# Delta rule of a hybrid S5 and gated DeltaNet layer: the first inverse factor is formed by VectorE from a transposed PSUM tile instead of copied by ScalarE

**Trace summary.** The page is one execution under the profiler, slowest core; times in us unless marked ns, Lnnn a source line. Parts: engine busy times, 40 slices in busy tenths (PEclk is TensorE's granted clock), DMA queues, the critical chain, the costliest instruction groups (busy, mean ns, idle before and its releaser), DMA issues. The chain is left out here.

```text
span 3221.5 us, 40285 instructions
## 1 busy us (share of the span) xinstructions
PE 2935.2 (91%) x14309; PEld 2458.4 (76%) x14309; DVE 2253.9 (70%) x2013; ACT 1489.4 (46%) x1379; POOL 287.1 (9%) x282
## 2 busy tenths in 40 slices
PE   3599999999998999889999959999999999999991
PEld 1478888888886788778878858888888888888881
DVE  7666566666665878324533448888889898899886
ACT  2323323332232223125321227777777777777773
POOL 0010011001110323001100000000000000000003
PEclk6799999999999999969999859999999999999995
DMA  9433344444444344355565149999999999999994
GB/s 392 190 131 147 146 156 153 153 160 146 163 150 136 104 113 112 85 211 204 209 235 196 70 182 414 405 401 396 398 395 400 402 400 394 396 398 404 402 398 171
DMA packets 150605, 814.82 MB, mean 253 GB/s; under 512 B 34176, under 2 KB 42992, under 8 KB 60176
## 3 DMA queue, kind: packets, MB, share of 16 engines
q1 hardware_dynamic: 125120, 686.25, 55.5%
q0 software_dynamic: 17904, 87.90, 7.2%
q10 hardware_dynamic: 7520, 39.85, 3.0%
HBM read 745.80 MB, written 68.13 MB: 253 GB/s over the span
## 5 line engine op out<-in xcount | busy, mean ns | idle before, releaser
L2182 DVE TENSOR_TENSOR e_w_lo<-e_w_raw,e_w_hi 128x2048 fp32r<-128x2048 f32 x435 | 985.8, 2288 | 150.0 <-ACT e_w_hi L2178 150.0
L2178 ACT ACTIVATE e_w_hi<-e_w_raw 128x2048 fp32r<-128x2048 f32 x435 | 829.0, 1918 | 320.3 <-PE e_ps L81 234.6
L79 PE MATMUL e_ps<-e_w_hi,e_x_hi 128*128 128x512 f32 x1152 | 453.3, 394 | 1.5 <-DVE e_x_lo L2276 1.5
L80 PE MATMUL e_ps<-e_w_lo,e_x_hi 128*128 128x512 f32 x1152 | 449.6, 390 | 0.0
L81 PE MATMUL e_ps<-e_w_hi,e_x_lo 128*128 128x512 f32 x1152 | 449.5, 390 | 0.0
L79 PE MATMUL g_proj<-h_hi,g_w_hi 128*128 128x512 f32 x832 | 350.9, 422 | 8.6 <-DVE g_w_lo L574 6.7
L81 PE MATMUL g_proj<-h_hi,g_w_lo 128*128 128x512 f32 x832 | 330.7, 397 | 0.0
L80 PE MATMUL g_proj<-h_lo,g_w_hi 128*128 128x512 f32 x832 | 330.1, 397 | 0.0
L79 PEld LDWEIGHTS e_ps<-e_w_hi,e_x_hi 128*128 128x128 f32 x1152 | 216.9, 188 | 52.8 <-DVE e_w_lo L2182 6.6
L81 PEld LDWEIGHTS e_ps<-e_w_hi,e_x_lo 128*128 128x128 f32 x1152 | 216.8, 188 | 45.8
L80 PEld LDWEIGHTS e_ps<-e_w_lo,e_x_hi 128*128 128x128 f32 x1152 | 217.0, 188 | 44.2
(11 more groups left out here) (453 smaller groups left out, 4777.0 us busy)
## 6 DMA issues: line engine op xcount, KB each, us to landing
e_w_raw<-in_w_experts_dram SPq DMA_DIRECT2D x435, 1024.0 KB, 7.5
g_ada_w<-in_w_mod_dram SPq DMA_DIRECT2D x64, 1024.0 KB, 4.8
g_w_raw<-in_w_in_dram SPq DMA_DIRECT2D x54, 1024.0 KB, 4.9
a_w<-in_w_ada_dram SPq DMA_DIRECT2D x32, 1024.0 KB, 7.5
mix_raw<-in_w_mix_dram SPq DMA_DIRECT2D x20, 1024.0 KB, 5.4
g_w_raw<-in_w_in_dram POOLq DMA_DIRECT2D x19, 1024.0 KB, 5.2
y_moe<-e_y ACTq DMA_DIRECT2D x18, 1024.0 KB, 8.6
mix_raw<-in_w_out_dram SPq DMA_DIRECT2D x16, 1024.0 KB, 4.8
```

The costliest lines, as they stand in the source:

```text
L79: pe.matmul(out, w_hi, a_hi, start=start, stop=False)
L80: pe.matmul(out, w_hi, a_lo, start=False, stop=False)
L2178: act.activation(w_hi[:, c % SPLIT, :], w_raw[:, c % RAW, :], ACT.Copy).then_inc(s["hi"], 1)
L2182: dve.tensor_tensor(w_lo[:, c % SPLIT, :], w_raw[:, c % RAW, :], w_hi[:, c % SPLIT, :].bitcast(F32), ALU.subtract).then_inc(s["lo"], 1)
```

**Timings so far.**

- time, median of 3 runs: 3223.97 us (3209.1 to 3225.16)
- the profiled execution's own time: 3223.05 us
- its span: 3221.5 us
- TensorE (PE) busy: 2935.2 us, 91% of the span
- VectorE (DVE) busy: 2253.9 us, 70%
- ScalarE (ACT) busy: 1489.4 us, 46%
- GpSimd (POOL) busy: 287.1 us, 9%
- ScalarE's copy `x_sb<-ps`, L512: 8 times, 597 to 599 ns each, first at 209.3 us, last at 939.1 us

**Reference program.**

```python
lmat = jnp.where(strict, jnp.einsum('bhncd,bhnsd->bhncs', k_beta, k) * decay, 0.0)
eye = jnp.eye(CHUNK, dtype=q.dtype)
t_inv = lax.linalg.triangular_solve(eye + lmat, jnp.broadcast_to(eye, lmat.shape),
                                    left_side=True, lower=True)
u = jnp.einsum('bhncs,bhnse->bhnce', t_inv, v_beta)
w = jnp.einsum('bhncs,bhnsd->bhncd', t_inv, k_beta * jnp.exp(g)[..., None])
attn = jnp.where(causal, jnp.einsum('bhncd,bhnsd->bhncs', q, k) * decay, 0.0)
```

**Change tried.** The masked product goes to a tile of its own (`vb_tok`, which is free at that time) in place of `xt_sb`. TensorE transposes this product itself, and no longer the identity minus it, so it waits for the mask (`lm1`) and not for the subtraction (`xt0`). The identity minus the transposed product is then formed by VectorE straight out of PSUM into `x_sb`, where ScalarE copied. On VectorE the product `attn` now stands ahead of the subtraction for `xt_sb`. What is computed is the same.

```diff
--- before.py
+++ after.py
@@ -507,9 +507,6 @@
                         ins = act.activation(dt_sb[:, n * CH:(n + 1) * CH], dt_sb[:, n * CH:(n + 1) * CH], ACT.Exp,
                                              bias=cols[:, NGH, n:n + 1])
                     ins.then_inc(s["dt"], 1)
-                if slot == 20:
-                    act.wait_ge(s["xt_tr"], h + 1)
-                    act.activation(x_sb[:], b[:], ACT.Copy).then_inc(s["x0"], 1)
                 if slot == 21:
                     act.wait_ge(s["evac"], h * TILES + (AHEAD + 1))
                     act.wait_ge(s["y_n"], h)
@@ -701,17 +698,23 @@
                     dve.wait_ge(s["dtb"], h + 1)
                     dve.tensor_tensor(ltb[:], ltb[:], b[:], ALU.mult).then_inc(s["lt"], 1)
                     dve.wait_ge(s["lt"], h + 1)
-                    dve.tensor_tensor(chunks(xt_sb[:]), chunks(ltb[:]),
+                    dve.tensor_tensor(chunks(vb_tok[:]), chunks(ltb[:]),
                                       masks[:, 0:1, :].to_broadcast([P, NC_, CH]), ALU.mult).then_inc(s["lm1"], 1)
+                    dve.tensor_tensor(dt_sb[:], dt_sb[:], c[:], ALU.mult).then_inc(s["attn"], 1)
                     dve.wait_ge(s["lm1"], h + 1)
                     dve.tensor_tensor(chunks(xt_sb[:]),
                                       ident[:].rearrange("p (a n) -> p a n", a=1).to_broadcast([P, NC_, CH]),
-                                      chunks(xt_sb[:]), ALU.subtract).then_inc(s["xt0"], 1)
-                    dve.tensor_tensor(dt_sb[:], dt_sb[:], c[:], ALU.mult).then_inc(s["attn"], 1)
+                                      chunks(vb_tok[:]), ALU.subtract).then_inc(s["xt0"], 1)
+                if slot == 19:
+                    dve.wait_ge(s["xt_tr"], h + 1)
+                    dve.tensor_tensor(chunks(x_sb[:]),
+                                      ident[:].rearrange("p (a n) -> p a n", a=1).to_broadcast([P, NC_, CH]),
+                                      chunks(b[:]), ALU.subtract).then_inc(s["x0"], 1)
                 if slot == 20:
                     dve.wait_ge(s["edcol"], h + 1)
                     dve.wait_ge(s["st_ps"], h * NC_)
                     dve.wait_ge(s["half_h"], h + 1)
+                    dve.wait_ge(s["xt0"], h + 1)
                     dve.tensor_tensor(chunks(kd_tok[:]), chunks(e[:]),
                                       cols[:, ED, :].rearrange("p (c a) -> p c a", a=1).to_broadcast([P, NC_, CH]),
                                       ALU.mult).then_inc(s["kd"], 1)
@@ -848,8 +851,8 @@
                     transposes(e, kqv[:, K, :])
                     transposes(a, kqv[:, V, :]).then_inc(s["p3"], 1)
                 if slot == 19:
-                    pe.wait_ge(s["xt0"], h + 1)
-                    transposes(b, xt_sb[:]).then_inc(s["xt_tr"], 1)
+                    pe.wait_ge(s["lm1"], h + 1)
+                    transposes(b, vb_tok[:]).then_inc(s["xt_tr"], 1)
                 if 21 <= slot < 21 + 2 * (LEVELS - 1):
                     n = (slot - 21) // 2
                     if (slot - 21) % 2 == 0:
```

**Estimate beforehand.** The prediction took TensorE to set the time in this stage. Per head 1.75 us gained less 0.7 given back, 8 x (1.75 - 0.7) = 8 us, gave about 3215 us, range 3205 to 3227.

**After the run.** The edit hardly moved the run time (-0.22%).

The changed kernel takes 3211.09 us (median of 20 runs, 3202.32 to 3215.9), the kernel before 3218.34 us in the same comparison (20 runs, 3207.93 to 3225.16). The ratio is 0.9978, with a 95% interval of 0.9969 to 0.9987: about 7 us faster, 4 to 10 us by the interval. The profiled execution's span went from 3221.5 to 3212.8 us.

A forecast was written before the change was run, and what follows sets the result against it.

The forecast's parts named there:

- its 1.8 us of waiting for VectorE's subtraction: TensorE's idle time before transposing the first inverse factor; nearly all goes, 8 x 1.79 = 14.3 us at most.
- the next tight place: First x_new: VectorE's two subtractions end by 637.3, TensorE's product began at 637.81; about 1.2 us to spare.
- The mis-sized term: Part given back per head through VectorE's one more operation on PSUM (0.67 us) and TensorE's earlier arrival: 0.7 us.
- the shift: At the first x_new, VectorE's lateness relative to TensorE: up to 1.7 + 0.7 = 2.4 us.
- its own 1.2 us of loss: At the first x_new: shift up to 2.4 us against about 1.2 us to spare; loss put at 0.7 us per head.
- a relief that did not come: Ahead of the first x_new: waits on GpSimd move too and take up some of the shift; loss put at 0.7 us.
- The strongest case against the gain: Subtraction waits for GpSimd's second masking, VectorE's queue some 2.3 us later; each head loses about 0.5 us, 3228 us.

**Why the prediction held, and the term that was off.**

- **The cause of the gain.** The forecast said that TensorE sets the time in this stage and that its 1.8 us of waiting for VectorE's subtraction in each of 8 heads would nearly all go. That is the main cause, and it is shown: TensorE's distance from a head's first products of the delta rule to the first product that reads the new `x_sb` fell from 9.93 to 8.26 us, 1.67 us per head, and with this wait alone put back (and ScalarE's copy still away) the kernel took 3219.29 us, 1.0005 times the time before (0.9993 to 1.0017), against 0.9978 (0.9969 to 0.9987) with it away. ScalarE's relief, the obvious other reason, gives nothing: ScalarE was waiting 6.24 us ahead of that copy.
- **Not 1.75 but 1.67 us.** The forecast took nearly the whole wait of 1.79 us as the gain of a head, 1.75 us. In one head TensorE's last matmul ended at 622.03 us, the mask at 622.09, and the transpose began at 622.15: 0.12 of the 1.79 us stay.
- **Where VectorE becomes the limit.** The forecast named the first update of `x_sb` by VectorE as the next tight place. It is: before, VectorE idled 0.70 us ahead of the updates of `xt_sb` and `x_sb`; after, it comes to them without a break, and TensorE waits 0.33 us for the new `x_sb` in each head. The distance from the first product to the one that reads the update grew from 6.15 to 6.63 us, and the next from 5.61 to 5.71. With one accumulation of 1.28 us moved behind this update the wait was zero and these distances were those of before, so it is VectorE's queue and not TensorE's own path.
- **The mis-sized term: what the extra operation costs VectorE's queue.** The forecast put it at 0.7 us per head, the price of one operation on PSUM. The operation itself was priced right (0.67 us), the queue was not. From the product with `b` (L702 before, L699 after) to the start of the accumulations VectorE needed 7.14 us before and 7.16 after: the extra 0.6 us of issue distance is paid by the attn product, which now stands where the subtraction had waited for GpSimd and for the mask. With the attn product put back behind the subtraction, the subtraction took 1.65 us in place of 1.17 and TensorE's wait grew to 1.0 us per head. So the shift was 1.7 us and not 2.4; with about 1.2 us to spare that leaves 0.5, and 0.48 us were lost at this product and 0.10 at the next, 0.58 in all. The forecast had cut its own 1.2 us of loss (2.4 less 1.2) to 0.7 because waits on GpSimd would move too; they did not help there: the two accumulations ahead of the update took 3.62 us and not 3.50. That its 0.7 us came near the 0.58 is luck in part: an operation priced 0.7 us too dear, and 0.5 us taken off for a relief that did not come.
- **The strongest case against the gain did not come.** In it the subtraction for `xt_sb`, now later, would have waited for GpSimd's second masking as well, and the gain would have been lost. In one head the subtraction ended at 623.78 us, 0.55 us behind the end of the first of GpSimd's two maskings (the pair lasted from 621.61 to 624.94), so it got in after the first one.
- **The sum.** 8 us were forecast, 3215 us. The distances inside the heads give 8 x 1.09 = 8.7 us, the medians of 20 runs 7.25 us. That agrees well within the interval of 4 to 10 us. The absolute time, 3211 us, lies 4 us below the forecast mainly because the kernel before came out at 3218.34 and not 3223.97 us over 20 runs.

**What to carry to other kernels.**

When an engine that sets the time waits for the second of two operations, see whether it can work on the result of the first and the second be done behind it: here a transpose and a subtraction from the identity change places. Then price the gain by the next operand on the same path: subtract the idle time of the engine that makes it from the shift, and look at what the reordering does to collisions before adding the price of an extra operation. And read the effect of a small change from distances between fixed instructions in many repetitions; they agreed here to some hundredths of a microsecond, while the runs of one kernel lay 8 to 22 us apart.

**What the runs showed of the hardware.**

**VectorE beside GpSimd.** One subtraction of 128x512 with both operands in SBUF took 0.69 us when GpSimd was idle, 1.63 when it began 0.5 us behind GpSimd's first masking, and 1.17 when it began 1.0 us behind it. In all 8 heads of the kernels before and after it ended 0.55 us behind the end of the first of GpSimd's two maskings, whenever it began. GpSimd was held up as well: in one head its two maskings took 1.62 and 1.74 us beside VectorE's mask and subtraction, and 1.29 and 1.28 us when they were started behind the subtraction. The product with one operand in PSUM that ran beside the first masking took its usual 0.68 us. The Trainium skill, "Trainium Architecture — The Big Picture", section "What this means for kernel authors", says of the port pair that VectorE and GpSimd share that "it's an exclusive lock (not a bandwidth split)". The trace agrees: the end of the subtraction follows GpSimd's by those 0.55 us, and its time is not stretched by a ratio.

**TensorE's clock between the heads.** Ahead of a head's sums of squares (one-column matmuls) TensorE waits for ScalarE's squares, 2.86 us in six heads, 3.3 us in the first and 1.1 us in the eighth. One of the six, ScalarE's last square and TensorE behind it:

```profile
600.99 0.63 ACT L486 ACTIVATE g_xt_sb<-g_kqv 128x512 f32<-128x512 f32 x1 [1.97 <-DVE g_kqv L644]
...
601.72 1.84 PE L825 MATMUL g_ps<-g_ones_col,g_x_sb 128*128 128x1 f32 x8 [2.85 <-issue]
```

In every head of all six profiled kernels that left this wait as it was, the granted clock fell to 0.50, the lower of its two levels (1.2 and 2.4 GHz), between 1.3 us ahead of the end of the wait and 3.1 us behind it, and stayed there for about 3 to 10 us. Two heads of the changed kernel (start and end, length in us, busy us and count of PE, PEld, DVE, ACT and POOL, granted clock, DMA share, GB/s; a clock between 0.50 and 1.00 is the mean of a row in which it changed):

```profile
601.70:604.00 2.30, 2.28 (x11) 2.30 (x12) 0.00 (x0) 1.22 (x1) 0.00 (x0) 0.50 0.00 0
604.00:606.00 2.00, 2.00 (x8) 1.90 (x9) 0.20 (x1) 0.70 (x3) 0.00 (x0) 0.50 0.00 0
606.00:608.00 2.00, 2.00 (x6) 1.52 (x6) 1.30 (x2) 1.95 (x2) 0.00 (x0) 0.50 0.00 0
```

```profile
705.70:707.00 1.30, 1.27 (x12) 1.30 (x12) 0.00 (x0) 1.23 (x1) 0.00 (x0) 1.00 0.00 0
707.00:709.00 2.00, 2.00 (x9) 1.81 (x10) 0.20 (x1) 1.11 (x3) 0.00 (x0) 0.58 0.00 0
709.00:711.00 2.00, 2.00 (x8) 1.61 (x8) 1.72 (x2) 1.53 (x2) 0.00 (x0) 0.57 0.00 0
711.00:713.00 2.00, 2.00 (x20) 2.00 (x19) 1.84 (x3) 0.00 (x0) 0.00 (x0) 1.00 0.38 49
```

In the first the clock is low from the first sums of squares, and the stretch from there to the products with `kqv`, the first of the delta rule, takes 16.1 us; in the second it falls later and for less, and the stretch takes 14.6. Which heads are short changes from kernel to kernel: 0, 3, 5 and 7 (counted from 0) before, 2, 5, 6 and 7 after, with sums that happen to be alike (123.1 and 122.8 us). In the kernel with one accumulation moved behind the update of `x_sb` the stretch took 17.4 us in three heads and 131.7 us in all, and the gain of 4.6 us that the distances show was lost in the profiled execution. With 11 spare matmuls in the wait, which left 0.42 us of it in six heads, 0.85 in the first and none in the eighth, the clock still fell in six heads, for about 3 us; in two it stayed at 1.00. One of these two:

```profile
494.70:497.00 2.30, 2.26 (x18) 2.25 (x19) 0.00 (x0) 1.50 (x3) 0.00 (x0) 1.00 0.00 0
497.00:499.00 2.00, 2.00 (x15) 1.78 (x15) 1.11 (x2) 1.98 (x3) 0.00 (x0) 1.00 0.00 0
```

The stretches came to 113.3 us in all, and the kernel took 3200.95 us (0.9951 times the time before, 0.9933 to 0.9969), with work that nothing reads. So the wait is part of what the clock falls behind; what the other part is was not tried. Whether these stretches also make up the scatter between runs of one kernel stays open, since only one execution of each was profiled. What comes behind the eighth head's sums of squares is another part of it: it took 2303.7 us before and 2303.8 after, but 2293.0 to 2299.1 in the other profiled executions. Of this the changes touch only the eighth head's own delta rule and the stretch ahead of it, a few us at most.
